# An eight-core transformer layer in fp32: the opening's warm-up matmuls, squares and first norm rearranged

**Profile.** The page is one execution under the profiler, slowest core; times in us unless marked ns, Lnnn a source line. Parts: engine busy times, 40 slices in busy tenths (PEclk is TensorE's granted clock), DMA queues, the critical chain, the costliest instruction groups (busy, mean ns, idle before and its releaser), DMA issues.

```text
span 973.2 us, 10854 instructions; the slowest of 8 cores (965.1 to 973.2 us)
## 1 busy us (share of the span) xinstructions
PE 917.8 (94%) x4102; PEld 629.2 (65%) x4102; DVE 673.3 (69%) x760; ACT 573.0 (59%) x747; POOL 93.4 (10%) x76
## 2 busy tenths in 40 slices
PE   6899999999999999999999999999999989987686
PEld 4776677778888888888855555555555554454342
DVE  5887556666654432322379889999988899997875
ACT  6754554655221222121367888888888887866675
POOL 0000000000000000000000033333333330000001
PEclk9999999999999999999999999999999999988899
DMA  8985557665222263256999999999999999999991
GB/s 268 317 263 174 176 170 212 194 200 169 71 69 81 87 200 103 87 174 191 276 324 336 341 336 342 337 340 335 332 335 337 334 332 337 338 337 335 339 323 51
DMA packets 35662, 241.00 MB, mean 248 GB/s; under 512 B 4502, under 2 KB 4886, under 8 KB 7446
## 3 DMA queue, kind: packets, MB, share of 16 engines
q1 hardware_dynamic: 34000, 237.26, 75.0%
q10 hardware_dynamic: 1610, 3.06, 1.3%
HBM read 239.77 MB, written 0.52 MB: 247 GB/s over the span
## 4 chain that ended last, share of the span: by engine, by line
PE 51%; DVE 24%; DMA 13%; ACT 7%; issue 3%; SPq 1%; ACTq 0%; DVEq 0%
DVE ring_lo L871 18%; DMA ring<-in_weights 11%; PE bank L1263 6%; PE bank L1265 6%; PE bank L1264 6%; PE bank L1228 5%; PE bank L1230 5%; PE bank L1229 5%; PE bank L1277 4%; PE bank L1279 4%; PE bank L1278 4%; ACT w_hi L564 3%; DVE spare_lo L871 3%; ACT tap L691 2%; DVE tap L1087 1%
## 5 line engine op out<-in xcount | busy, mean ns | idle before, releaser
L871 DVE TENSOR_TENSOR ring_lo<-ring,w_hi 128x1024 fp32r<-128x1024 f32 x380 | 465.1, 1260 | 183.5 <-ACT w_hi L564 182.2
L564 ACT ACTIVATE w_hi<-ring 128x1024 fp32r<-128x1024 f32 x380 | 384.7, 1056 | 234.1 <-PE bank L1265 107.7
L1277 PE MATMUL bank<-w_hi,n_hi 128*66 128x512 f32 x352 | 139.0, 395 | 0.5 <-DVE n_lo L1077 0.5
L1278 PE MATMUL bank<-w_hi,n_lo 128*66 128x512 f32 x352 | 138.3, 393 | 0.0
L1279 PE MATMUL bank<-ring_lo,n_hi 128*66 128x512 f32 x292 | 114.9, 393 | 0.0
L531 POOL TENSOR_TENSOR tap<-tap,tap 128x256 f32<-128x256 f32 x22 | 36.3, 1651 | 688.5 <-DVE tap L1087 688.5
L1263 PE MATMUL bank<-w_hi,a_hi 128*128 128x512 f32 x256 | 101.4, 396 | 0.0
L1264 PE MATMUL bank<-w_hi,a_lo 128*128 128x512 f32 x256 | 99.6, 389 | 0.0
L1228 PE MATMUL bank<-a_hi,w_hi 128*128 128x512 f32 x224 | 90.4, 404 | 1.3 <-DVE ring_lo L871 1.3
L1230 PE MATMUL bank<-a_hi,ring_lo 128*128 128x512 f32 x224 | 87.9, 393 | 0.0
L1229 PE MATMUL bank<-a_lo,w_hi 128*128 128x512 f32 x224 | 87.7, 392 | 0.0
(11 more groups left out here) (213 smaller groups left out, 1177.2 us busy)
## 6 DMA issues: line engine op xcount, KB each, us to landing
ring<-in_weights SPq DMA_DIRECT2D x191, 1024.0 KB, 17.9
spare<-in_weights SPq DMA_DIRECT2D x28, 1024.0 KB, 16.1
xs<-in_x SPq DMA_DIRECT2D x8, 512.0 KB, 12.1
ring<-in_weights SPq DMA_DIRECT2D x4, 512.0 KB, 20.4
bias<-in_bias ACTq DMA_DIRECT2D x1, 1056.0 KB
ring<-in_weights SPq DMA_DIRECT2D x4, 256.0 KB, 8.4
h<-in_x_own ACTq DMA_DIRECT2D x1, 528.0 KB
gain_row<-in_gain_rows ACTq DMA_DIRECT2D x1, 512.0 KB, 9.8
```

Of the source, the lines that this page charges most:

```text
L564: nc.scalar.activation(high_part(n), raw(n), ACT.Copy).then_inc(hi_ready, 1)
L871: nc.vector.tensor_tensor(low_part(n), raw(n), high_part(n).bitcast(F32), ALU.subtract).then_inc(lo_ready, 1)
L1277: nc.tensor.matmul(out, x_hi[:, kt, t0:t1], hi, start=kt == 0, stop=False)
L1278: nc.tensor.matmul(out, x_lo[:, kt, t0:t1], hi, start=False, stop=False)
```

**Starting point.**

| | before |
|---|---|
| measured time, median of 3 runs | 969.91 us (967.92 to 971.07) |
| the profiled execution: its time / span of its slowest core | 974.97 us / 973.2 us |
| spans of the 8 cores | 965.1 to 973.2 us |
| mean granted TensorE clock of the cores | 0.984 to 0.992 |
| busy: PE, DVE, ACT, POOL | 917.8, 673.3, 573.0, 93.4 us |
| DMA moved, mean rate over the span | 241.00 MB, 248 GB/s |

**Reference program.**

```python
def rmsnorm(x, g):
    y = x * lax.rsqrt(jnp.mean(x * x, axis=-1, keepdims=True) + EPS)
    return y * g

def reference(x, p, norm_mix, w_in, ...):      # x: (1, 512, 2048), fp32
    a = rmsnorm(h, norm_mix[i])
    proj = a @ w_in[i]                         # 2048 x 7168
    hq, hf, hi, hg, aq, ak, av = jnp.split(proj, split_idx, axis=-1)
    y_hg = hgrn2_mixer(hq, hf, hi, hg, lb_all[i], hg_norm[i])
    y_att = chunk_attention(aq, ak, av, rel_bias[i])
    h = h + jnp.concatenate([y_hg, y_att], axis=-1) @ w_out[i]
    h = h + conv_ffn(rmsnorm(h, norm_ffn[i]), w_up[i], conv_w[i], conv_b[i], w_down[i])
    gate = jax.nn.sigmoid(rmsnorm(h, norm_ple[i]) @ w_ple_gate[i])
    h = h + gate * (p[i] @ w_ple_proj[i])
    return rmsnorm(h, final_norm)
```

**Change tried.**

- TensorE starts with 13 matmuls of `ones` by `ones` (128 columns) into bank 7, before the first tiles; nothing reads them.
- ScalarE takes no square between the rows of `a_hi`: all 16 squares come after the last row, with `high(4)`, `high(5)` and `high(6)` ahead of squares 0, 4 and 8. VectorE's sums follow in the same pattern. `high` and `low` of halves 7 to 9 now come before the square roots and reciprocals, not in the main loop.
- `window_norm` on TensorE comes after half 5, not after half 4, and has only the ten matmuls with two columns (the sums per token as a column); the matmul that spread the sums over 128 x 512 is gone, and so are ScalarE's square root and VectorE's reciprocal of 128 x 512.
- From the reciprocals per token VectorE writes four diagonals (`ident` x `tok_rstd`), TensorE multiplies `ones` by them after half 7 (`norm_rows`), and ScalarE copies the 128 x 512 result to `rstd` at its step 8. The first two evacuations (`keys`) move from after halves 2 and 3 to VectorE's step 9 or later.
- The eight transfers of constants are issued by SyncE between units 6 and 7 of the weights, on the queue of the weights, not by ScalarE after the squares. `ident` has a semaphore of its own.

```diff
@@ -55,7 +55,8 @@
 
 
 SQUARES = 6
-EARLY_SQ = {4: 0, 6: 1, 8: 2, 10: 3, 12: 4}
+WARM = 13
+NORM_AT = 5
 
 RING = 7
 QUARTERS = 8
@@ -121,7 +122,7 @@
 KEYS_AT = []
 for _h in range(HEADS):
     SC_AT.append(max([LAST["K", _h] + 2, AQ_T[_h // GH] + 1] + [x + 2 for x in SC_AT[-1:]]))
-    KEYS_AT.append(max([LAST["K", _h] + 1] + [x + 1 for x in SC_AT[_h - 2:_h - 1] if _h >= 2]))
+    KEYS_AT.append(max([LAST["K", _h] + 1, NORM_AT + 4] + [x + 1 for x in SC_AT[_h - 2:_h - 1] if _h >= 2]))
     PT_AT.append(max([step_after(SC_AT[-1], 3.5)] + [x + 1 for x in PT_AT[-1:]]))
 LEVEL_AT = [LAST["F", 3] + 2, LAST["F", 7] + 2]
 HIST_AT = [LEVEL_AT[0] + LEVELS + 1, LEVEL_AT[1] + LEVELS]
@@ -254,6 +255,8 @@
         score_at = cursor[0]
         sq = [put(f"sq{i}", [P, S]) for i in range(SQUARES)]
         sq_sum = put("sq_sum", [P, S])
+        cursor[0] = score_at + 2 * 4 * S
+        diag = put("diag", [P, S])
         cursor[0] = score_at
         own_tok = [put(f"own_tok{i}", [P, S]) for i in range(2)]
         cursor[0] = score_at
@@ -269,7 +272,6 @@
         f_pre = put("f_pre", [P, S])
         f_sig = put("f_sig", [P, S])
         k_sig = put("k_sig", [P, S])
-        root = put("root", [P, S])
         o_gate, o_sq, o_rs = k_sig, f_sig, f_pre
 
         cursor[0] = score_at
@@ -362,6 +364,7 @@
         x_in = [sem(f"x_in{i}") for i in range(8)]
         gain_in = sem("gain_in")
         const_in = sem("const_in")
+        eye_in = sem("eye_in")
         h_in = sem("h_in")
         row_in = sem("row_in")
         consts = sem("consts")
@@ -371,6 +374,9 @@
         sq_added = sem("sq_added")
         ms_done = sem("ms_done")
         root_ready = sem("root_ready")
+        tok_ready = sem("tok_ready")
+        diag_ready = sem("diag_ready")
+        rows_done = sem("rows_done")
         rstd_ready = sem("rstd_ready")
         hi_ready = sem("hi_ready")
         lo_ready = sem("lo_ready")
@@ -496,6 +502,15 @@
             for i in range(4, 8):
                 load_x(i)
             for u in range(2, HALVES // 2):
+                if u == RING:
+                    sp.dma_start(ident[:], eye).then_inc(eye_in, 16)
+                    sp.dma_start(lbl[:], lb_logits).then_inc(const_in, 16)
+                    sp.dma_start(hgn[:], hg_gain).then_inc(const_in, 16)
+                    sp.dma_start(flag[:], halo_flag).then_inc(const_in, 16)
+                    sp.dma_start(mask[:], masks).then_inc(const_in, 16)
+                    sp.dma_start(p_own[:], pT).then_inc(const_in, 16)
+                    sp.dma_start(bias[0:T], bias_rows).then_inc(const_in, 16)
+                    sp.dma_start(conv_c[:], conv).then_inc(const_in, 16)
                 if before[u] is not None:
                     sp.wait_ge(half_done, 2 * before[u] + 2)
                 elif slot_of[u] == PLACES - 1:
@@ -577,7 +592,7 @@
 
                 act.wait_ge(half_done, LAST[kind, c] + 1)
                 if i == 0:
-                    act.wait_ge(rstd_ready, 1)
+                    act.wait_ge(tok_ready, 1)
                 if i >= 2:
                     act.wait_ge(own_turned, i - 1)
                 nc.scalar.activation(own_tok[i % 2][0:T, :], bank[2 + i % 2][0:T, :], ACT.Copy,
@@ -741,28 +756,15 @@
                 if m == 7:
                     high(2)
                     high(3)
-                if m in EARLY_SQ:
-                    square(EARLY_SQ[m])
-            for m in range(len(EARLY_SQ), 8):
+            for m in range(KT):
+                if m % 4 == 0 and m < 12:
+                    high(4 + m // 4)
                 square(m)
-            high(4)
-            for m in range(8, 12):
-                square(m)
-            high(5)
-            for m in range(12, KT):
-                square(m)
-            act.dma_start(ident[:], eye).then_inc(const_in, 16)
-            act.dma_start(lbl[:], lb_logits).then_inc(const_in, 16)
-            act.dma_start(hgn[:], hg_gain).then_inc(const_in, 16)
-            act.dma_start(flag[:], halo_flag).then_inc(const_in, 16)
-            act.dma_start(mask[:], masks).then_inc(const_in, 16)
-            act.dma_start(p_own[:], pT).then_inc(const_in, 16)
-            act.dma_start(bias[0:T], bias_rows).then_inc(const_in, 16)
-            act.dma_start(conv_c[:], conv).then_inc(const_in, 16)
-            high(6)
+            high(7)
+            high(8)
+            high(9)
 
             act.wait_ge(ms_done, 1)
-            nc.scalar.activation(root[:], bank[7][:], ACT.Sqrt, bias=eps[:], scale=1.0 / D)
             nc.scalar.activation(tok_root[:, 0:ST], bank[6][:, 0:2 * ST].rearrange("p (j two) -> p j two", two=2)[:, :, 0],
                                  ACT.Sqrt, bias=eps[:], scale=1.0 / D)
             nc.scalar.activation(tok_root[0:T, ST:ST + 1], bank[6][0:T, 2 * ST:2 * ST + 1],
@@ -780,7 +782,10 @@
                         upper_gate(c)
                 if n - 2 in H_TURN:
                     stream_high(*H_TURN[n - 2])
-                if 6 < n + AHEAD < HALVES and n > 1 and n + AHEAD in SPLITS:
+                if n == NORM_AT + 3:
+                    act.wait_ge(rows_done, 1)
+                    nc.scalar.activation(rstd[:], bank[7][:], ACT.Copy).then_inc(rstd_ready, 1)
+                if 9 < n + AHEAD < HALVES and n + AHEAD in SPLITS:
                     high(n + AHEAD)
                 if n == LB_AT:
                     act.wait_ge(lb_step, 1)
@@ -884,7 +889,8 @@
 
             def lower_bounds():
 
-                dve.wait_ge(const_in, 8 * 16)
+                dve.wait_ge(const_in, 7 * 16)
+                dve.wait_ge(eye_in, 16)
                 nc.vector.tensor_copy(halo_first[0:T, 0:HALO], ident[0:T, OWN:T])
                 nc.vector.tensor_copy(halo_first[0:T, HALO:T], ident[0:T, 0:OWN]).then_inc(order_ready, 1)
                 step(nc.vector.tensor_tensor(lb[:, 0, :], lbl[:, 0, :], lbl[:, 1, :], ALU.max))
@@ -1122,20 +1128,23 @@
                 if m == 7:
                     low(2)
                     low(3)
-            for m in range(1, 8):
+            for m in range(1, KT):
+                if m % 4 == 0:
+                    low(3 + m // 4)
                 add_square(m)
-            low(4)
-            for m in range(8, 12):
-                add_square(m)
-            low(5)
-            for m in range(12, KT):
-                add_square(m)
-            low(6)
+            low(7)
+            low(8)
+            low(9)
             dve.wait_ge(root_ready, 1)
             nc.vector.reciprocal(tok_rstd[:, 0:ST], tok_root[:, 0:ST])
-            nc.vector.reciprocal(tok_rstd[0:T, ST:ST + 1], tok_root[0:T, ST:ST + 1])
-            nc.vector.reciprocal(rstd[:], root[:]).then_inc(rstd_ready, 1)
-            dve.wait_ge(rstd_ready, 1)
+            step(nc.vector.reciprocal(tok_rstd[0:T, ST:ST + 1], tok_root[0:T, ST:ST + 1]))
+            settle()
+            dve.wait_ge(eye_in, 16)
+            for j in range(ST):
+                inst = nc.vector.tensor_scalar(diag[:, j * P:(j + 1) * P], ident[:], tok_rstd[:, j:j + 1], None, ALU.mult)
+                if j == 0:
+                    inst.then_inc(tok_ready, 1)
+            inst.then_inc(diag_ready, 1)
 
             for n in range(1, HALVES + 5):
                 for c in range(4):
@@ -1148,6 +1157,8 @@
                         add_down(c)
                 for hd in range(HEADS):
                     if n == KEYS_AT[hd]:
+                        if hd == 0:
+                            dve.wait_ge(rstd_ready, 1)
                         keys(hd)
                     if n == LAST["F", hd] + 1:
                         evac_tile(HEADS + hd, f_pre)
@@ -1158,7 +1169,7 @@
 
                 if n == LAST["D", DC - 1] + 1:
                     low(n + AHEAD - 1)
-                if 6 < n + AHEAD < HALVES and n > 1 and n != LAST["D", DC - 1] and n + AHEAD in SPLITS:
+                if 9 < n + AHEAD < HALVES and n != LAST["D", DC - 1] and n + AHEAD in SPLITS:
                     low(n + AHEAD)
                 if n == LB_AT:
                     lower_bounds()
@@ -1349,12 +1360,19 @@
 
                 pe.wait_ge(sq_added, KT - 1)
                 pe.wait_ge(consts, 1)
-                nc.tensor.matmul(bank[7][:], ones[:], sq_sum[:], start=True, stop=True)
                 for j in range(ST + 1):
                     cols = slice(j * P, (j + 1) * P) if j < ST else slice(S - T, S)
                     mm = nc.tensor.matmul(bank[6][0:cols.stop - cols.start, 2 * j:2 * j + 2], sq_sum[:, cols],
                                           ones[:, 0:2], start=True, stop=True)
                 mm.then_inc(ms_done, 1)
+
+            def norm_rows():
+
+                pe.wait_ge(diag_ready, 1)
+                for j in range(ST):
+                    mm = nc.tensor.matmul(bank[7][:, j * P:(j + 1) * P], ones[:], diag[:, j * P:(j + 1) * P],
+                                          start=True, stop=True)
+                mm.then_inc(rows_done, 1)
 
             def turn_own(i):
 
@@ -1479,6 +1497,9 @@
```

(7 more changed lines are left out.)

**Predicted.** TensorE waits for inputs and VectorE's order, bounds from about 50 us to the values, then the weight stream does. 1.26 + 1.38 + 1.6 - 0.5 = 3.7 us off 969.9 gives 966.2 us, 8 in 10 from 962.8 to 969.8.

**Effect.** New time over old: 0.9977, so close to no change.

| | before | changed |
|---|---|---|
| measured time, median of 12 runs each, side by side | 970.03 us (967.84 to 971.78) | 968.18 us (966.38 to 969.66) |
| ratio, 95% interval | | 0.9977 (0.9968 to 0.9987) |
| profiled execution: time / span of the slowest core | 974.97 / 973.2 us | 967.22 / 965.4 us |

The change makes the kernel 0.23% faster, 1.85 us. The two profiled executions are 7.8 us apart, four times as much as the medians, so the spans are no measure here: from the end of half 300 on, the cores took 211.9 us in the mean in the execution of before and 207.7 us in the changed one, with nothing changed there. The opening is the measure.

A forecast was written before the change was run, and what follows sets the result against it.

The forecast's parts named there:

- The wait before half 4: TensorE before half 4: 1.26 us waiting for its lower part won, with three sums of squares ahead instead of seven.
- The norm: TensorE, one half later: the 1.38 us wait for the sum of squares goes; diagonals about equal the 1.13 us matmul.
- the diagonals wait: TensorE after half 7: the diagonals may cost 0.5 us of waiting.
- The falls of the granted clock: TensorE, half 5: 1.6 us lost to the halved clock, won back; only some cores show it, the slowest probably.
- What the prediction held against itself: Opening: more gaps before 23 us, a later clock fall and delayed weights; some 3 us more for each, 972.5 us.
- The clock did fall later: Warmed TensorE meets more gaps before 23 us; clock falls later where TensorE bounds; some 3 us more.
- The constants queued ahead of halves 14 and 15: Weights' queue: constants ahead of unit 7 delay weights; some 3 us more.
- The 972.5 us given for that case: Whole kernel: the time if the counter-case comes, with some 3 us more for each.
- microseconds won before 50 us shift everything behind them: Opening: microseconds won before 50 us should shift all that follows.
- The warm-up brings nothing: TensorE's idle 8.35 us at the start: first tiles may run at full clock, but nothing expected, inputs landing at 21.80 us.

**Why the prediction was right in direction and too large in size.**

The prediction gave 966.2 us (962.8 to 969.8), 3.7 us faster; the kernel took 968.18 us, 1.85 us faster. The measured gain is the opening's. Measured by the end of TensorE's last matmul of a half of the weights, mean over the eight cores of one trace each, half 9 ends 2.15 us earlier and half 300 still 2.04 us earlier. The 2.15 us are put together from three pieces and a rest, each read from the traces of the two kernels:

- **The wait before half 4, 0.76 us in the mean; 1.26 us were forecast.** On the six cores whose clock did not fall there, half 4 took 7.02 us with its wait; in the changed kernel it takes 6.46 us in the mean, the bare 24 matmuls 5.44 us: 0.56 us won. On the two others the wait was 2.04 and 2.10 us long, not 1.12 to 1.34, and some 0.8 us more was won. This is the step that failed. The prediction counted how many sums stand ahead of half 4's lower part (seven, now three) and took it that the last wait ends with the count. But the change also puts all squares behind the last row and behind the upper part of half 4, whose weights land only at 30.0 us. VectorE stood 2.96 us before its first sum, and its part was ready at 35.56 us, where the old order had it ready at 35.78 us. With five squares put back between the rows, where ScalarE otherwise idles at landings, half 4 took 5.44 us on all cores.
- **The norm, 0.56 us; 0.88 us were forecast (1.38 us less a wait of 0.5 us).** Before, half 5 took 3.54 us over its 5.44 us on the cores without a fall; now the norm adds 1.33 us after half 5 and 1.65 us after half 7, 2.98 us together. The gap of 1.38 us is gone as forecast, and the diagonals wait 0.44 us as forecast. The rest is the late squares again: the sum ends only as half 5 does, both at 46.8 us on the slowest core. With five squares put back, the two pieces cost 1.01 and 0.92 us, and TensorE no longer waits for the diagonals on seven of eight cores.
- **The falls of the granted clock, 0.6 us in the mean; 1.6 us were forecast for the slowest core.** In the trace before, three cores fell to half (1.2 GHz) behind the gap at the norm and lost 1.6 us each, 0.6 us in the mean over eight. Two fell inside half 4, took 7.4 us for its matmuls where the others took 5.7 to 5.8, and got those 1.6 us back, as the sum was then ready when half 4 ended. Three didn't fall. In six traces with the norm after half 5 (the changed kernel, and those without warm-up, with a longer one, with early squares, with the constants on ScalarE and with the factor at full width) no core falls between 30 and 50 us. The prediction gave the whole loss to the slowest core; when cores fall differently in each execution, the gain of the slowest is less than that. How often the kernel before falls rests on one trace.

The remaining 0.2 us lies before half 3 ends, where one execution differs from another by more, and isn't put down to anything.

What the prediction held against itself came in part. The clock did fall later on one core of the changed kernel, at 26.5 us behind a wait of 1.88 us for inputs: it took 14.7 us from half 1 to half 3, the others 12.1 us, 0.3 us in the mean. The constants queued ahead of halves 14 and 15 delayed nothing: from half 10 to half 20 the changed kernel took 24.28 us and the kernel before 24.27 us. The 972.5 us given for that case isn't quite the sum of its terms: 3 us for each of the two on top of 966.2 us are 972.2 us.

What was right: microseconds won before 50 us shift everything behind them. Half 10 to half 300 takes 694.6 to 695.0 us in every trace taken, also in the one whose opening was 8 us longer. The warm-up brings nothing: without the thirteen matmuls half 9 ended at 55.19 us, the same, and with twenty, which do make the first tiles (TensorE's first matmuls of inputs and weights) run at the full clock, half 1 and half 3 ended no earlier, as TensorE then waited 1.92 us for the inputs on the core shown and on three cores the clock fell behind such a wait. With thirteen, in the changed kernel, the clock was up for some 3 us, fell in or just behind the 2.35 to 3.12 us of idle time, and all but the first matmuls of the first tiles ran at half. The Trainium skill states the reason (TensorE: Matmul & The Clock Gate, Part 1: The HAM clock gate): the throttled clock is the default state, and activity is what releases it. The traces agree in the main: with 2.83 us between warm-up and work on the slowest core the first tiles had half the clock, and with twenty matmuls and 0.49 to 2.12 us between they had the full one on all eight cores. But the length of the gap alone doesn't decide: in the kernel with thirteen matmuls and five squares between the rows, one core of eight kept the full clock across 3.30 us.

The main cause, outright: the change wins by moving the norm behind half 5, which takes the wait for the sum of squares, and the falls of the clock behind it, out of TensorE's way (some 1.2 of the 2.15 us at half 9), and by a shorter wait before half 4 (0.76 us); its own late squares cost as much as all of that (2.09 us) and keep it from twice the gain. With the late squares and the norm after half 4, as it stood, the wait grew to 5.47 us on the slowest core, the clock fell on all eight, and the kernel took 977.23 us against 970.37 us before. With the norm after half 5 and five squares between the rows it took 966.03 us, ratio 0.9954 (0.9940 to 0.9969), where the change as made has 0.9977 (0.9968 to 0.9987). Putting the squares back moved half 9 by 2.09 us: 1.02 us of it before half 4, 0.32 us at the norm's sums, 0.68 us at the diagonals. No run moved the norm alone in the kernel before, so the split between the norm's place and the rest is read from traces and not isolated. Moving the constants to SyncE saved 1.04 us in the mean (with them on ScalarE half 9 ended at 56.23 us), 0.8 us of it waiting for the diagonals and the rest one core's fall of the clock. That the late squares and the diagonals had made this wait themselves is argued, not shown: no run had the constants on ScalarE and the squares between the rows. The diagonals in place of a 3.33 us reciprocal changed half 10 by 0.11 us.

Left open: without the warm-up and with the factor at full width the opening equals the changed kernel's to 0.11 us at half 10, and yet the measured ratios are 0.9989 and 0.9992 beside 0.9977. The intervals overlap, and no trace shows a difference between them; whether a part of it lies behind half 300 wasn't settled. The same holds for the constants on ScalarE: 1.04 us at half 9, but a ratio of 0.9997, some 1.9 us above the changed kernel's.

**What to carry to other kernels.**

When work moves off the gaps of an engine, read first what it filled: squares between the rows cost nothing (half 3 ended at 34.80 us with them and at 34.87 us without), because ScalarE stood at landings of inputs there, and behind the rows they stood in series with everything. Don't count the instructions ahead of the awaited one; find the last wait that its whole chain meets, from the landing on. A warm-up of TensorE is worth trying only where the pace of the first matmuls, not the landing of their inputs, sets the end of the stage.

**What the runs showed of the hardware that was not expected.**

- The granted clock fell behind some waits and not behind others of the same length. In the trace before, waits of 1.34 to 1.38 us at the norm were followed by a fall on three of six cores, waits of 2.04 and 2.10 us before half 4 by one on both, and waits there of 1.12 to 1.34 us by none on six. In the six traces with the norm after half 5, once the first tiles had begun, seven cores fell behind a wait of 1.78 to 2.98 us, and others met waits of 2.11, 2.17 and 2.41 us without a fall.
- Eight issued transfers hold ScalarE for 4.5 to 5.9 us over the cores of two traces (41.90 to 47.80 us on one core with the constants on ScalarE behind the late squares, 37.22 to 42.07 us in the kernel before), and their size says little: 0.5 KB of `flag` took 0.45 to 1.01 us and 1056 KB of `bias` 0.65 to 1.15 us.
- The increments are exact: with no wait a half of 24 matmuls of 512 columns took 5.44 us on every core, 0.227 us for each matmul, and 290 halves behind the opening differ by under 0.4 us between kernels.
